# Keys, values and states of a bidirectional RWKV layer in each core's own order of chunks, with the chain of states inside the states loop

## The diff under test

- The keys, low-rank inputs and hidden rows are stored in rows of one chunk and one partition; the values are stored by an indirect DMA, each token to the row that it has in this core's order. The predicated selection of the values' inputs goes.
- A new block, windows, stands ahead of states. It fetches by indirect DMA, with a table of row numbers of this core, the core's own windows and all keys of the 14 other chunks in the core's order: those before its own forward, then those behind it backward.
- states works on 14 chunks. The two directions are one chain of 14 positions, cut by a factor of 0 at the core's own chunks. One tile's chain runs while the next tile's operators are made: one link at each of 14 places of TensorE's and ScalarE's programs. After every second link the state goes to memory, and the own preparation fetches the two that the core needs.
- The transposes of the keys' part of the operators become products with the identity that are summed into the operator's group.
- own_feed_forward's down projections become three fp32r products each, of high and low parts that ScalarE and VectorE make.

```diff
-                    sp.dma_start(saved[n * P:(n + 1) * P, :], h[:, n, :]).then_inc(s_save, 16)
+                    sp.dma_start(saved[:, :, n, :].rearrange("c p t -> p c t"),
+                                 h[:, n, :].rearrange("p (c t) -> p c t", t=CH)).then_inc(s_save, 16)
...
+                            dst = key[hf * HALF // CH:(hf + 1) * HALF // CH, :, i, :].rearrange("c p t -> p c t")
+                            sp.dma_start(dst, chunks(out[:, m % RS, :])).then_inc(s_st[m % RS], 16)
...
+                def scatter(g):
+
+                    job, hf = groups[g]
+                    for i in banks[g] if job in wide else ():
+                        slot = m[0] % RS
+                        m[0] += 1
+                        if job == "v":
+                            pool.wait_ge(s_ev, left[g, i])
+                            column = 2 * (hf * HALF // P + i // 2) + i % 2
+                            at = bass.IndirectOffsetOnAxis(place[:, column:column + 1], 0)
+                            pool.indirect_dma_start(scr["vt"], at, out[:, slot, :], None).then_inc(s_put[slot], 16)
+
+                pool.wait_ge(s_place, 16)
...
-                def select(n):
-
-                    if valued[n + 1] == valued[n]:
-                        return
-                    dve.wait_ge(s_c, 16)
-                    dve.wait_ge(s_z, valued[n + 1])
-                    hf = groups[steps[n][0]][1]
-                    dve.copy_predicated(chunks(z[:, n % RY, :]), chunks(turned[:, hf * HALF:(hf + 1) * HALF]),
-                                        chunks(y[:, n % RY, :])[:, :, ::-1]).then_inc(s_sel, 1)
-
...
+def windows(nc, sems, old_sems, io, scr, rows, kall, first, k_o, hn_o, wide_h, v_o, hid_o, r_o, g_o):
...
+                def gather(dst, name, column, done):
+                    n = dst.shape[0]
+                    at = bass.IndirectOffsetOnAxis(rows[0:n, column:column + 1], 0)
+                    src = scr[name]
+                    pool.indirect_dma_start(dst, None, src, at).then_inc(s[done], 16)
+
+                identity(pool, idn, s["mem"], 0)
+                pool.memset(first[:, :, :], 0.0).then_inc(s["zero"], 1)
+                pool.wait_ge(s["rows"], 16)
+                for m in range(EDGE):
+                    gather(hg[:, m, :], "h", G_OWN + m, "h")
+                gather(vg[:, :], "vrow", G_VALUE, "value")
+                gather(ve[:, :], "vrow", G_VALUE + 1, "value")
+                for n in range(NPOS):
+                    gather(kall[:, n, :, :].rearrange("p k t -> p (k t)"), "key", G_POS + n, "key")
+                for m in range(EDGE):
+                    gather(kg[:, m, :], "key", G_OWN + m, "own_key")
+                old_sems.clear(pool)
+                pool.wait_ge(s["key"], 16 * NPOS)
...
+                pe.wait_ge(s["value"], 32)
+                for t in range(KT):
+                    f = slice(t * P, (t + 1) * P)
+                    pe.transpose(pa[:, t // 4, (t % 4) * P:(t % 4 + 1) * P], vg[:, f], idn[:, :])
+                    mm = pe.matmul(pa[:, 2, 2 * t:2 * t + 2], ve[:, f], idn[0:2, 0:2], start=True, stop=True)
+                mm.then_inc(s["turn"], 1)
+
+                pe.wait_ge(s["g"], 48)
+                pe.wait_ge(s_x[1], 5)
+                for t, (f, m) in enumerate(((0, P), (P, RG - P))):
+                    for k in range(KT):
+                        mm = pe.matmul(pb[0:m, t, 0:WIN], w1[:, k, f:f + m], x[1][:, k, :], start=k == 0, stop=k == KT - 1)
+                mm.then_inc(s["hid"], 1)
+
+                pe.wait_ge(s_x[0], 5)
+                pe.wait_ge(s["v"], V_N)
+                for q in range(QUARTERS):
+                    pe.wait_ge(s["w"], 16 * QUARTERS)
+                for t in range(KT):
+                    for k in range(KT):
+                        mm = pe.matmul(tile(pa, t), w0[:, k, t * P:(t + 1) * P], x[0][:, k, :], start=k == 0, stop=k == KT - 1)
+                mm.then_inc(s["r"], 1)
+                pe.wait_ge(s["act"], 2)
+                for t in range(KT):
+                    f = slice(t * P, (t + 1) * P)
+                    pe.matmul(tile(pb, t), w2a[:, f], hida[:, :], start=True, stop=False)
+                    mm = pe.matmul(tile(pb, t), w2b[:, f], hidb[:, :], start=False, stop=True)
+                mm.then_inc(s["gate"], 1)
...
+def states(nc, sems, io, scr, kall):
...
+                def send_snaps(t):
+
+                    pool.wait_ge(s["carry"], carried(t, NPOS - 1))
+                    pool.dma_start(scr["snap"][0:SNAPS, :, t, :].rearrange("b p j -> p b j"),
+                                   snap[t % 2][:, :, :]).then_inc(s_snap[t % 2], 16)
+
+                def values(t):
+
+                    after(pool, s["link"], NPOS * (t - 1))
+                    src = scr["vrow"][0:LEN, t * P:(t + 1) * P].rearrange("(n s) (h i) -> s n h i", s=CH, h=2)
+                    for hh in range(2):
+                        pool.dma_start(SV[t % 2][half[1 - hh], :, hh, :], src[:, :, hh, :]).then_inc(s_v[t % 2], 16)
+
+                def body(i, early, mid, late, linked):
...
+                def carry(t, n):
+
+                    q = t % 2
+                    act.wait_ge(s["link"], NPOS * t + n + 1)
+                    if n + 1 < NPOS:
+                        for hh in range(2):
+                            act.activation(SV[q][half[hh], n + 1, hh, :], pc[half[hh], :], ACT.Copy,
+                                           scale=onward[half[hh], t, n:n + 1]).then_inc(s["carry"], 1)
+                    if n % 2:
+                        if n == 1:
+                            after(act, s_snap[q], 16 * (t // 2))
+                        act.activation(snap[q][:, n // 2, :], pc[:, :], ACT.Copy,
+                                       scale=decay[:, t, n:n + 1]).then_inc(s["carry"], 1)
+
+                def body(i, early, mid, late, linked):
...
-                def own_keys(t, blocks):
-
-
-                    dve.wait_ge(s["zero"], 1)
-                    for n in blocks:
-                        lo, a, e = OWN * n - 1, max(OWN * n - 1, 0), OWN * (n + 1)
-                        after(dve, s["pick"], PICKS * t + 2 * n)
-                        dve.scalar_tensor_tensor(k_o[:, t, a - lo:e - lo], k_[:, a:e], pick[:, n:n + 1],
-                                                 k_o[:, t, a - lo:e - lo], ALU.mult, ALU.add).then_inc(s["pick"], 1)
-                        if n + 1 < BLOCKS:
-
-                            f = OWN * (n + 1) + CH - 1
-                            dve.wait_ge(s["pick"], PICKS * t + 2 * n + 1)
-                            dve.scalar_tensor_tensor(k_o[:, t, WIN - 1:WIN], k_[:, f:f + 1], pick[:, n:n + 1],
-                                                     k_o[:, t, WIN - 1:WIN], ALU.mult, ALU.add).then_inc(s["pick"], 1)
...
+                    dve.tensor_tensor(ops[i % 2][:, odd::2, :, :][:, PAIRED[g]], pairs(pm[:, at % 2, 0:size(UNITS[g]), :]),
+                                      one[:, :, :].unsqueeze(1).to_broadcast(shape), ALU.add).then_inc(s["md"], 1)
...
+                        for j in range(UNITS[gg].start, UNITS[gg].stop) if kind == "O" else ():
+
+                            hh, c = j % 2, j - j % 2 + g % 2
+                            mm = pe.matmul(pm[half[1 - hh], at % 2, j - UNITS[gg].start, :], x[:, 2, c, :], one[:, hh, :], start=False,
+                                           stop=j + 2 >= UNITS[gg].stop)
...
+                def link(t, n):
+
+                    q = t % 2
+                    if n == 0:
+                        pe.wait_ge(s_v[q], 32 * (t // 2 + 1))
+                        pe.wait_ge(s["md"], MD_N * (t + 1))
+                    after(pe, s["carry"], carried(t, n - 1))
+                    for hh in range(2):
+                        mm = pe.matmul(pc[half[hh], :], ops[q][:, n, hh, :], SV[q][:, n, hh, :], start=True, stop=True)
+                    mm.then_inc(s["link"], 1)
+
+                def body(i, early, mid, late, linked):
                     t = i + 2
+                    left = iter(range(NPOS))
+
+                    def one_link():
+                        if linked:
+                            link(i - 1, next(left))
+
                     if late:
-                        for kind in "ABRK":
-                            within(kind, i)
-                    if mid:
-                        within("L", i + 1)
+                        within("A", i, 0)
+                        within("A", i, 1)
+                    one_link()
+                    if late:
+                        within("B", i, 0)
+                        within("B", i, 1)
+                    one_link()
+                    for g in range(2):
+                        if late:
+                            within("R", i, g)
+                        one_link()
...
-def chain_and_windows(nc, sems, old_sems, io, scr, ops, decay, first, hn_o, h_o, v_o, hid_o, r_o, g_o):
...
-                for n in range(STEPS):
-                    if V_AT <= n < V_AT + KT // 2:
```

(121 more changed lines are left out.)

776 lines of the change are left out of this document (327 added, 449 removed).

## The computation

```python
def wkv7_scan(r, w, k, v, a, bb):
    def step(state, inp):
        r_t, w_t, k_t, v_t, a_t, b_t = inp
        sa = jnp.einsum('zbhij,zbhj->zbhi', state, a_t)
        state = (state * w_t[..., None, :] + sa[..., :, None] * b_t[..., None, :]
                 + v_t[..., :, None] * k_t[..., None, :])
        return state, jnp.einsum('zbhij,zbhj->zbhi', state, r_t)
...
    r, k, v = f32(mix(0) @ w_rkv[0]), f32(mix(1) @ w_rkv[1]), f32(mix(2) @ w_rkv[2])
    lw = jnp.einsum('zbsr,zrd->zbsd', jnp.tanh(jnp.einsum('bsd,zdr->zbsr', xw, w1)), w2)
    decay = jnp.exp(-jnp.exp(-jax.nn.softplus(-(w0 + lw)) - 0.5))
    a_gate = jax.nn.sigmoid(a0 + la)
    kk = kk / jnp.maximum(jnp.linalg.norm(kk, axis=-1, keepdims=True), L2_EPS)
    y = wkv7_scan(...)      # z = 0 runs forward over the tokens, z = 1 backward
```

## The kernel as it stood

| | |
|---|---|
| median of 3 runs | 2176.34 us (2175.68 to 2177.75) |
| the profiled execution's own time | 2177.46 us |
| its span, slowest core (core 3) | 2175.7 us |
| spans of the 8 cores | 2157.2 to 2175.7 us |
| mean granted TensorE clock, slowest core | 0.867 |
| TensorE busy | 1796.8 us (83%) |
| VectorE busy | 1111.5 us (51%) |
| ScalarE busy | 612.5 us (28%) |
| GpSimd busy | 514.9 us (24%) |
| moved by DMA | 155.55 MB, mean 71 GB/s |

### Profiler output for the unedited kernel

How to read it: one execution, slowest core, us unless ns; L and a number is a source line. 1 busy time by engine, 2 the same in 40 slices (tenths; PEclk the granted TensorE clock), 3 DMA queues, 4 the chain that set the end, 5 groups by cost and what they waited for, 6 DMA issues and landing times. The chain is left out here.

```text
span 2175.7 us, 32083 instructions; the slowest of 8 cores (2157.2 to 2175.7 us)
## 1 busy us (share of the span) xinstructions
PE 1796.8 (83%) x13633; PEld 1480.4 (68%) x13633; DVE 1111.5 (51%) x1599; ACT 612.5 (28%) x869; POOL 514.9 (24%) x322
## 2 busy tenths in 40 slices
PE   3976899999999999876997658888876764588798
PEld 2764787788888878754775436666666763588686
DVE  7455224233243332569988356666663666743322
ACT  4223212122121221134544333343322313112111
POOL 2144321332222332003446311111110025400000
PEclk9997999999999999988998756787778975558899
DMA  6132101222101111031121301111105920113694
GB/s 184 30 108 58 49 28 40 58 59 58 37 22 59 58 58 56 4 124 60 49 87 39 119 15 23 34 23 24 22 12 123 231 77 20 44 23 82 226 275 160
DMA packets 194352, 155.55 MB, mean 71 GB/s; under 512 B 88113, under 2 KB 170417, under 8 KB 194210
## 3 DMA queue, kind: packets, MB, share of 16 engines
q1 hardware_dynamic: 194210, 153.50, 25.1%
HBM read 135.31 MB, written 18.16 MB: 71 GB/s over the span
## 5 line engine op out<-in xcount | busy, mean ns | idle before, releaser
L108 PE MATMUL f_up<-l_x_hi,f_w_hi 128*128 128x512 f32 x704 | 282.6, 401 | 17.1 <-DVE l_x_lo L906 9.0
L109 PE MATMUL f_up<-l_x_lo,f_w_hi 128*128 128x512 f32 x704 | 281.1, 399 | 0.0
L110 PE MATMUL f_up<-l_x_hi,f_w_lo 128*128 128x512 f32 x704 | 281.0, 399 | 0.0
L875 DVE SCALAR_TENSOR_TENSOR f_t<-f_up,l_taps,f_t 128x1023 f32<-128x1023 f32 x44 | 56.3, 1279 | 379.7 <-ACT f_t L729 379.7
L892 DVE TENSOR_TENSOR l_h<-f_dn,l_h 128x512 f32<-128x512 f32 x176 | 115.8, 686 | 114.0 <-PE f_dn L110 113.3
L108 PEld LDWEIGHTS f_up<-l_x_hi,f_w_hi 128*128 128x128 f32 x704 | 133.6, 190 | 55.4 <-POOL l_x_lo L810 10.9
L110 PEld LDWEIGHTS f_up<-l_x_hi,f_w_lo 128*128 128x128 f32 x704 | 133.9, 190 | 32.6
L109 PEld LDWEIGHTS f_up<-l_x_lo,f_w_hi 128*128 128x128 f32 x704 | 134.0, 190 | 31.7
L108 PE MATMUL f_dn<-f_a_hi,f_wo_hi 128*128 128x512 f32 x352 | 139.9, 397 | 16.6 <-DVE l_h L892 9.6
L791 POOL TENSOR_TENSOR f_w_lo<-l_ff_w,f_w_hi 128x1024 fp32r<-128x1024 f32 x44 | 111.4, 2552 | 166.8 <-ACT f_w_hi L721 166.7
L109 PE MATMUL f_dn<-f_a_lo,f_wo_hi 128*128 128x512 f32 x352 | 138.5, 393 | 0.0
(11 more groups left out here) (545 smaller groups left out, 3795.9 us busy)
## 6 DMA issues: line engine op xcount, KB each, us to landing
l_ff_w<-ffn_in SPq DMA_DIRECT2D x44, 512.0 KB, 7.1
l_ff_w<-ffn_in SPq DMA_DIRECT2D x22, 1024.0 KB, 12.3
f_wo<-ffn_out SPq DMA_DIRECT2D x11, 1024.0 KB, 6.3
l_ff_wo<-ffn_out SPq DMA_DIRECT2D x11, 1024.0 KB, 6.7
l_mix_w<-w_rkv SPq DMA_DIRECT2D x16, 512.0 KB, 3.9
ch_SV<-scr_vt SPq DMA_DIRECT2D x56, 128.0 KB, 6.5
fn_x<-fnet_fold SPq DMA_DIRECT2D x8, 512.0 KB, 6.5
fn_xr<-x_feat SPq DMA_DIRECT2D x8, 512.0 KB, 5.1
```

Source lines behind the costliest of these rows:

```text
L108: pe.matmul(out, whi, xhi, start=first, stop=False)
L109: pe.matmul(out, whi, xlo, start=False, stop=False)
L110: return pe.matmul(out, wlo, xhi, start=False, stop=last)
L875: dve.scalar_tensor_tensor(t[u][i][:, 1:S], flat[:, 0:S - 1], c[:, bass.ds(k, 1), 0], t[u][i][:, 1:S], ALU.mult, ALU.add).then_inc(s_conv, 1)
```

## Measured

Run time went down by 2.5%.

The changed kernel takes 2124.05 us (median of 5 runs) beside 2177.34 us of the kernel before. The ratio is 0.9746, with a 95% interval of 0.9729 to 0.9762: 2.5% faster. The medians lie 53 us apart. Forecast were 2096 us, 80 us less. In some executions the cores of one die show a lower granted clock and take some per cent longer; the ratios here leave these out, and of the kernel with links that wait for no copy only two of five executions are left (2101.07 and 2103.19 us).

The account below looks back on a forecast made before the run. It took the states loop, chain and window work as stages one behind another, their sum on the path. It wrote 2176 - 89 + 5 - 5 + 4 = 2101, less 5 for the selection: 2096 us, 8 in 10 between 2050 and 2150.

Parts of the forecast that it names:

- The chain stage goes and the windows get a block: Between states loop and own-block preparation: separate chain stage goes, windows get their own block; 164 down to 75, -89 us.
- An eighth less work in the loop: States loop: 14 chunks for 16 take an eighth of TensorE's 326 busy us, -41 us.
- The picks vanish: States loop: VectorE's key picks go, for which TensorE waited 34.3 us for the operators; -25 us.
- 98 of the 112 links stand between other work: States loop: links put between other work cost some 0.5 us each, +56 us.
- The last tile's links, alone: End of the states loop: the last tile's 14 links stand alone, 1.1 us of round trip a link; +15 us.
- Last feed-forward: Down projections of the last feed-forward: products become three passes, -9, weight loads may take back half; -5 us.
- Stores: Keys, h and values stored in 256-byte pieces or by scatter end later; +4 us.
- the selection that leaves the projection: Keys' projection: the mirror selection leaves it and may give 5 us more.
- The strongest way to the other side: States loop: in-order queues make 112 links cost 1.4 us each, gathers take 40: 2217 us; chance of slower 0.06.

## Afterwards

### Why the direction was right and the gain too high

Some words first. A link is one step of the chain of states: two matmuls of TensorE and two or three copies of ScalarE. The steady part of the states block reaches from its first operator to its last, with the start-up before it and the last tile's links behind it. Gram products are TensorE's 64x64 products of key operands in that loop.

The gain is work that left the states loop: VectorE's picks of the core's own keys and two of 16 chunks. The chain's move by itself only breaks even: chain and windows took 147 us as a stage of their own, the windows alone take 64 in the changed kernel, which saves 83; and the links cost 82 us inside the states loop, measured by leaving them out (2131 to 2049 us on one chip). Leaving the picks out of the kernel before gave 34.5 us in the traces of the states block and 29 us of the kernel's time, and the two chunks gave 21.6 us in the traces; the last feed-forward got 7.6 us shorter; the way to the end of the projection became 10.6 us longer. The traces sum: -83 + 82 - 34.5 - 21.6 - 7.6 + 10.6 + 1 is -53. That the chain breaks even is the work of its place: with the 14 links of a tile in one bunch, everything else as in the changed kernel, the kernel took 2200 us on that chip, 69 more, and was 0.7% slower than the kernel before.

The forecast was 2096 us, and 2124 were measured, inside the range of 2050 to 2150. The forecast's own terms were added up wrong: -89, +5, -5, +4 and -5 from 2176 give 2086, not 2096. Against the terms, -90, the traces' -53 is a miss of 37 us, point by point:

1. The chain stage goes and the windows get a block: -89 forecast, -83 measured (147 to 64). Right in mechanism, and 6 us off because two misses nearly cancel. The stage was taken for 164 us; its parts as read, 98, 55 and 9, make 162, of which 8 at the beginning were still the states block (its last operator began at 1655.4 us) and 6 at the end the next block (from 1803.6 us). The new block was taken for 75 us. The window block holds 24 gathers, of about 1.0 us of GpSimd each, and the first copy of the core's own rows began 14.4 us after the first gather was issued (1238.6 to 1253.0).

2. An eighth less work in the loop: -41 forecast. This is the step that failed. Between the kernel before without the picks and the changed kernel without the links, TensorE's busy time in the steady part did fall by 39.4 us (262.7 to 223.3), but that part got only 16.2 us shorter (287.8 to 271.6) and the start-up 5.4 (108.6 to 103.2): 21.6 us, 19 short. TensorE's idle time went from 25 to 48 us, with 19.5 us for VectorE's key operands and 10.1 us for a sigmoid that has to empty a PSUM bank before TensorE fills it again. The forecast took busy time off an engine as if it were time off the path; the waits behind it came up. And one wait is new and was put at nothing: the changed kernel has given one of the two banks of this product to the chain, and the 10.1 us stand in it with and without links, where the kernel before had 0.0. No run had only this, so the share of each wait in the 19 us is read from the traces and not shown.

3. The picks vanish: -25 forecast, from a wait of 34.3 us of TensorE for the operators. Alone taken out of the kernel before, they gave 29 us (interval 22 to 35), and in the trace of states 22.2 us of the steady part (310.0 to 287.8) and 12.3 of the start-up (120.9 to 108.6), where the forecast had not looked. 9.5 us more than the term.

4. 98 of the 112 links stand between other work; with all, +56 was forecast at 0.5 us each. Measured 58.4 us in the steady part (271.6 to 330.0), 0.60 a link, and 2.1 in the start-up: +60.5. The size was right, and in part by luck: it was told as a round trip to ScalarE, but with links that wait for no copy only 17 of the 58 us went. The other 41 came with TensorE's busy time. TensorE was busy 53.2 us more with links than without (223.3 to 276.5): the links' own matmuls are 40.2 us, and the gram products beside them went from 27.3 to 44.2 us. The price is also net of the idle time that links filled, above all the 19.5 us of point 2. So points 2 and 4 hang together: with both, the forecast had +15, and the states block without its last links got 38.9 us longer (from the kernel before without the picks to the changed one).

5. The last tile's links, alone: +15 forecast, +22 measured (22.8 us behind the last operator with links, 0.9 without). The forecast had 1.1 us for a bare link; the 14 stand 1.35 us apart on average. Every second one has a third copy, the snapshot's, before the next link may write its bank; towards the end the next link then starts 1.56 us later, and 1.23 where there is none. The last 3.6 us, from the issue of the snapshots' store to the next block, had no term.

6. Last feed-forward: -5 forecast, -7.6 measured (140.7 to 133.1). TensorE was busy 126.7 of the 140.7 us of this stage, and its busy time fell by 8.5 us (to 118.2) with the cheaper down products. No run had this change alone.

7. Stores +4, and -5 for the selection that leaves the projection, -1 together; +10.6 measured up to the projection's end. About 2 us are there at its start (959.7 to 961.8), behind the stores of h in 256-byte pieces. Most of the rest is the tail: the last eight scatters leave GpSimd 1.24 us apart, and the next block begins 8.1 us after the last of them, where before it began 2.6 us after SyncE's last issue. No run had the scatter alone, so its share is read from the traces and not shown by a test.

The misses are +6, +19, -9.5, +4.5, +7, -2.6 and +11.6 us, with 1 us in the blocks that the change leaves alone: 37.

The strongest way to the other side, in-order programs that couple ScalarE's copies and TensorE's links at 1.4 us a link, named a coupling that is there, but its wait is 17 of the 58 us, and a link cost 0.60 us between other work. Only with a tile's links in one bunch was that price reached: 1.36 us for each of the 84 links of the steady part, by its length with and without them.

The Trainium skill, page "TensorE: Matmul & The Clock Gate", section "Architectural detail: the array is 16× 32×32, not 1× 128×128", says that ScalarE and VectorE work strictly first in, first out. The trace agrees for ScalarE: two copies of 0.3 us each stood behind squares that waited 4.44 us for VectorE, and TensorE waited 3.38 us with them.

### What to carry to other kernels

A serial chain of small steps is cheap where each step stands between independent work of the same engines: here 0.60 us in place of 1.36, and that alone was 69 us. Of TensorE's waits before links a third, 12.7 of 39.1 us, stands before the first link of a tile, which is placed right where VectorE has yet to put the last operator down; whether a later place hides it was not tried. Do not read a loop's gain from fewer items as the busy time saved: here 39 us of TensorE's work gave 16, and TensorE then waited longer for VectorE's operands and for a bank. And when a helper job of another engine stands between two steps that the main engine waits for (picks between operators), the wait before the main engine's group prices it better than the helper's own busy time: 34.3 us of wait, 58.7 us of its own busy time (39.9 and 18.8), 29 us gained in this one case.

### What the runs showed of the hardware

The granted clock fell behind stretches in which TensorE mostly waited, and the products behind them ran at half speed. Windows of the changed kernel around the first five links of a tile (span's part in us, its length, busy times and counts of TensorE, its weight loads, VectorE, ScalarE and GpSimd, granted clock, DMA share, GB/s), then of the kernel without links at the same place:

```profile
1508.40:1511.50 3.10, 0.97 (x9) 0.76 (x8) 2.85 (x5) 0.97 (x2) 0.95 (x1) 1.00 0.11 33
1511.50:1517.30 5.80, 5.79 (x75) 4.90 (x75) 2.87 (x5) 2.61 (x7) 0.00 (x0) 0.56 0.22 22
1517.30:1521.10 3.80, 0.41 (x6) 0.30 (x4) 1.62 (x2) 1.55 (x3) 0.00 (x0) 0.50 0.00 0
1521.10:1525.00 3.90, 3.90 (x64) 3.51 (x64) 0.62 (x1) 1.55 (x5) 0.00 (x0) 0.50 0.01 4
```

```profile
1490.90:1492.70 1.80, 1.68 (x56) 1.57 (x56) 1.70 (x5) 0.32 (x1) 0.00 (x0) 1.00 0.20 61
1492.70:1495.90 3.20, 0.00 (x0) 0.00 (x0) 3.14 (x4) 0.00 (x0) 0.00 (x0) 1.00 0.31 28
1495.90:1498.50 2.60, 2.57 (x57) 2.46 (x57) 0.62 (x1) 2.33 (x2) 0.00 (x0) 0.59 0.12 16
```

With links the clock goes from 1.00 to 0.56 and 0.50 (2.4 to 1.2 GHz) after a stretch in which TensorE was busy for 1 of 3.1 us (the 0.56 is a mean over both levels), and 28 records of gram products take 1.76 us; without links the first 56 take 1.68 us at clock 1.00, that is half as much each, and only the later 56 come after a wait of 3.2 us and at 0.59. Over the steady part the granted clock is 0.75 with links and 0.83 without. The Trainium skill, page "TensorE: Matmul & The Clock Gate", section "Part 1: The HAM clock gate (the "warmup" mystery)", says that there are just the two levels, 1.2 and 2.4 GHz, and that the lower one is the default which activity lifts; the windows agree, with 0.50 behind the waits and 1.00 before them.

Links also split the sequence of the gram products, which took 17 us more with them (27.3 to 44.2). Where both act, the clock makes more of it than the split. With a tile's links in one bunch, 56 of them run unbroken at the lower level:

```profile
1525.20:1528.20 3.00, 2.89 (x56) 2.73 (x56) 1.07 (x2) 0.46 (x1) 0.00 (x0) 0.50 0.00 0
```

So 56 take 1.68 us at clock 1.00, 2.89 at 0.50, and 3.52 (twice 1.76) at 0.50 with a link between the halves: 1.21 us by the clock and 0.63 by the split. The three are from three kernels, and no run changed only one of the two.

A copy of 64 columns from PSUM with a scale for each partition took ScalarE 308 ns (208 of them, 292 to 311; duration in ns, least, median and greatest):

```profile
L1701 ACT ACTIVATE st_SV<-st_pc,st_onward x208: 292/308/311, 1411.7 to 1751.7; 64x64 f32<-64x64 f32 x104
```

The Trainium skill, page "VectorE: DVE Perf Modes", section "The TRN2 errata — SBUF-src ops pay a fixed extra latency per instruction", gives 172 cycles plus the column count at 1.2 GHz for such a copy, 197 ns by estimate; the trace is 111 ns above it, and the trace decides. Two or three of these in a row for each link are 0.6 to 0.9 of its bare 1.35 us.
